# A mixture-of-experts stage with 14 blocks instead of 19, and its rows returned through SBUF instead of DRAM

**Profile.** The page is one execution under the profiler, slowest core; times in us unless marked ns, Lnnn a source line. Parts: engine busy times, 40 slices in busy tenths (PEclk is TensorE's granted clock), DMA queues, the critical chain, the costliest instruction groups (busy, mean ns, idle before and its releaser), DMA issues.

```text
span 2227.1 us, 24788 instructions
## 1 busy us (share of the span) xinstructions
PE 2088.1 (94%) x9230; PEld 1332.9 (60%) x9230; DVE 1177.5 (53%) x2107; ACT 455.9 (20%) x944; POOL 133.7 (6%) x175
## 2 busy tenths in 40 slices
PE   9999798999999999998999999999999999999882
PEld 4445445888888745444787588878855333333330
DVE  2785655766676523387787377776446221221114
ACT  2226530110000011225112454411010100000003
POOL 1000000000000000000000143300000010000000
PEclk9999899999999999999999999999999999999986
DMA  8127503322131313211122000042445999999995
GB/s 264 62 99 284 203 1 68 112 96 76 40 140 67 119 39 113 67 47 39 38 91 99 1 2 1 2 154 77 169 198 208 396 425 426 427 425 426 427 393 230
DMA packets 98605, 364.72 MB, mean 164 GB/s; under 512 B 9500, under 2 KB 18129, under 8 KB 86705
## 3 DMA queue, kind: packets, MB, share of 16 engines
q1 hardware_dynamic: 88929, 340.62, 39.9%
q0 software_dynamic: 9456, 22.38, 2.9%
q10 hardware_dynamic: 96, 0.08, 0.0%
HBM read 357.01 MB, written 17.57 MB: 168 GB/s over the span
## 4 chain that ended last, share of the span: by engine, by line
PE 79%; DVE 13%; DMA 4%; issue 2%; ACT 2%; SPq 0%; DVEq 0%; ACTq 0%; POOLq 0%
PE bank L768 52%; PE bank L1587 9%; PE bank L1580 6%; DMA mem<-in_w_up 3%; PE bank L834 3%; PE bank L1259 2%; PE bank L1010 1%; PE bank L1561 1%; PE bank L879 1%; PE bank L1599 1%; DVE mem L2211 1%; DVE mem L1714 1%; DVE mem L1709 1%; DVE mem L1713 1%; DVE mem L1710 1%
## 5 line engine op out<-in xcount | busy, mean ns | idle before, releaser
L768 PE MATMUL bank<-mem 128*128 128x256 f32 (+7 forms) x5048 | 1337.8, 426 | 18.5 <-ACT mem L2649 9.5
L768 PEld LDWEIGHTS bank<-mem 128*128 128x128 f32 (+2 forms) x5048 | 927.5, 190 | 382.7 <-issue 257.5
L1587 PE MATMUL bank<-mem 128*64 128x512 f32 x1152 | 261.9, 610 | 22.4 <-DMA mem<-in_w_up 10.0
L2649 ACT ACTIVATE mem<-bank 128x512 f32<-128x512 f32 (+4 forms) x277 | 140.3, 506 | 315.7 <-PE bank L768 152.3
L1587 PEld LDWEIGHTS bank<-mem 128*64 128x64 f32 x1152 | 84.1, 140 | 190.2 <-issue 178.5
L2585 DVE TENSOR_TENSOR mem<-mem,bank 128x512 f32<-128x512 f32 x19 | 13.1, 691 | 267.5 <-PE bank L1587 174.4
L834 PE MATMUL bank<-mem 128*128 128x128 f32 (+1 forms) x740 | 118.3, 291 | 35.2 <-DVE mem L1869 13.9
L834 PEld LDWEIGHTS bank<-mem 128*128 128x128 f32 (+1 forms) x740 | 86.5, 145 | 89.8 <-DVE mem L1869 39.4
L1580 PE MATMUL bank<-mem 128*128 128x512 f32 x288 | 127.0, 596 | 4.1 <-ACT mem L2965 4.1
L2783 ACT ACTIVATE mem<-bank 128x512 f32<-128x512 f32 (+1 forms) x62 | 36.3, 586 | 459.5 <-PE bank L768 457.7
L1580 PEld LDWEIGHTS bank<-mem 128*128 128x128 f32 x288 | 53.5, 189 | 73.7 <-issue 68.4
(11 more groups left out here) (377 smaller groups left out, 1747.4 us busy)
## 6 DMA issues: line engine op xcount, KB each, us to landing
mem<-in_w_gate SPq DMA_DIRECT2D x35, 2048.0 KB, 23.2
mem<-in_w_up SPq DMA_DIRECT2D x35, 2048.0 KB, 25.3
mem<-in_w_down SPq DMA_DIRECT2D x34, 2048.0 KB, 26.7
mem<-in_w_in SPq DMA_DIRECT2D x18, 2048.0 KB, 7.8
mem<-in_w_ada SPq DMA_DIRECT2D x12, 2048.0 KB, 8.3
mem<-in_w_out SPq DMA_DIRECT2D x4, 2048.0 KB, 14.3
mem<-in_w_ple_gate SPq DMA_DIRECT2D x2, 2048.0 KB, 7.8
mem<-in_w_br_att SPq DMA_DIRECT2D x2, 2048.0 KB, 9.2
```

Source lines behind the costliest of these rows:

```text
L768: last = pe.matmul(o, l, r, start=(i == 0), stop=(i == len(pairs) - 1))
L1587: last_ = pe.matmul(o[here, :], lhs[:, k, here], w[:, k, cols], start=(k == 0), stop=(k == kk - 1))
L2649: C(act.activation(dst, src, ACT.Copy), act_free)
```

**Old kernel.**

| what | value |
|---|---|
| profiled execution, its own time | 2228.89 us |
| its span | 2227.1 us |
| PE busy | 2088.1 us (94%) |
| DVE busy | 1177.5 us (53%) |
| DMA, bytes moved | 364.72 MB |
| DMA rate in slices 32 to 38 of 40 | 425, 426, 427, 425, 426, 427, 393 GB/s |
| twin products (L1587) PE | 1152 instructions, 261.9 us busy |
| single products (L1580) PE | 288 instructions, 127.0 us busy |
| chain that ended last | PE 79%, DVE 13%, DMA 4% |

**Reference program.**

```python
def hier_moe(h, w_route_grp, w_route_exp, w_gate, w_up, w_down):
    ...  # one group of 8 experts per token, then 2 experts in it: e_idx, gates
    def expert_block(args):                  # 128 gathered rows, one expert
        xb, e = args
        hb = jax.nn.silu(xb @ w_gate[e]) * (xb @ w_up[e])
        return hb @ w_down[e]
    yb = lax.map(expert_block, (xs, blk_e)).reshape(rows, D)
    yb = yb * gate_buf[:, None].astype(yb.dtype)
    out = jnp.zeros((n_tok + 1, D), yb.dtype).at[tok_buf].add(yb)[:n_tok]

# in second_block
    y = hier_moe(h, ...)
    x = layer_norm(alpha * x + (1.0 + gt2) * y, ln_g[l, 1], ln_b[l, 1])
```

**Change tried.** Experts are now laid out as four singles, five twins, four blocks of four experts with 32 rows each ("quads") and one twin for the two fixed experts 30 and 31: 14 blocks, with 15 spare ones. The weight places are nine instead of ten. The gate weight of a row is gathered with its token and applied when the down product is evicted. The row is then put into the residual by a product with a one-hot matrix, and added there by the vector engine, for all four row tiles of x and both halves of the width. The scatter, its DRAM buffer, its read-back and the read-back of x are gone.

```diff
-SINGLES, TWINS, SPARE = 6, 13, 13
-MAIN = SINGLES + TWINS
+SINGLES, TWINS, QUADS, SPARE = 4, 5, 4, 15
+MAIN = SINGLES + TWINS + QUADS + 1
-ORDER_OF_KINDS = "TSTTSTSTSTSTTSTTTTT"
+ORDER_OF_KINDS = "TQSTQSTTQSTQST"
...
-        PLACES, SPARE_AT = 10, (0, 1, 2, 3, 4, 5)
+        PLACES = 9
...
                     for side, w in enumerate(ws):
-                        here = slice(side * HALF, side * HALF + HALF)
+                        here = slice(side * (P // len(ws)), (side + 1) * (P // len(ws)))
...
+            def rows_put(n):
+                pe.wait_ge(hot_ready, results_before(n) // 2 + 4)
+                for half, y_taken in enumerate((y0_taken, y1_taken)):
+                    pe.wait_ge(y_taken, n + 1)
+                    for q in range(NT):
+                        before = results_before(n) + 4 * half + q
+                        if before >= 2:
+                            pe.wait_ge(added, before - 1)
+                        o = banks[7 if q % 2 == 0 else 5 + half]
+                        pe.matmul(o[:, :], block_hot[:, q, :], yb[:, 0, half * 512:half * 512 + 512],
+                                  start=True, stop=True).then_inc(put, 1)
...
+            def last_rows_put():
+                pe.wait_ge(last_hot_ready, NT)
+                pe.wait_ge(added, results_before(MAIN - 1))
+                pe.wait_ge(y0_taken, MAIN)
+                pe.wait_ge(y1_taken, MAIN)
+                for q in range(NT):
+                    for half in range(2):
+                        pe.matmul(banks[(7 + 2 * q + half) % 8][:, :], last_hot[:, q, :],
+                                  yb[:, 1, half * 512:half * 512 + 512], start=True, stop=True).then_inc(last_put, 1)
...
                     expert_product(banks[5 + half][:, :], hbT, wd, slice(half * 512, half * 512 + 512), EFF // P)\
                         .then_inc(y_full, 1)
+                rows_put(n)
...
+                for q in range(NT):
+                    ts((block_hot, last_hot)[mine][:, q, :], const("iota"), float(q * P), slot_row[:, b:b + 1],
+                       ALU.add, ALU.is_equal).then_inc((hot_ready, last_hot_ready)[mine], 1)
                 for half, y_taken in enumerate((y0_taken, y1_taken)):
                     dve.wait_ge(y_full, 2 * n + half + 1)
-                    tt(yb[:, n % 2, at_], banks[5 + half][:, :], gate_rows[:, 1, at_], ALU.mult).then_inc(y_taken, 1)
+                    stt(yb[:, mine, at_], banks[5 + half][:, :], slot_gate[:, b:b + 1], gate_rows[:, 1, at_],
+                        ALU.mult, ALU.mult).then_inc(y_taken, 1)
+                for half in range(2):
+                    for q in range(NT):
+                        dve.wait_ge(put, before + 4 * half + q + 1)
+                        o = x[:, q, half * 512:half * 512 + 512]
+                        tt(o, o, banks[7 if q % 2 == 0 else 5 + half][:, :], ALU.add).then_inc(added, 1)
...
             for q in range(NT):
-                dve.wait_ge(x_grown, q + 1)
-                dve.wait_ge(y_back[q], 16)
-                V(stt(tail_y, y_of[:, 2 * q, :], gate_of[0][:, q:q + 1], x[:, q, :], ALU.mult, ALU.add))
-                V(stt(x[:, q, :], y_of[:, 2 * q + 1, :], gate_of[1][:, q:q + 1], tail_y, ALU.mult, ALU.add), var_ready)
+                for half in range(2):
+                    dve.wait_ge(last_put, 2 * q + half + 1)
+                    o = x[:, q, half * 512:half * 512 + 512]
+                    V(tt(o, o, banks[(7 + 2 * q + half) % 8][:, :], ALU.add), var_ready if half else None)
...
-            def scatter(n):
-                pool.wait_ge(y0_taken, n + 1)
-                pool.wait_ge(y1_taken, n + 1)
-                pool.indirect_dma_start(out=y_rows, in_=yb[:, n % 2, :], in_offset=None, ...)
...
-            for q in range(NT):
-                pool.dma_start(y_of[:, 2 * q:2 * q + 2, :],
-                               y_rows.rearrange("(j q p) n -> q p j n", j=2, p=P)[q]).then_inc(y_back[q], 16)
...
-            sp.dma_start(x, x_rows.rearrange("(q p) n -> p q n", p=P)).then_inc(x_back, 16)
```

More of the change, by code:

```diff
@@ L61 @@
 BIG = -3e38
-SINGLES, TWINS, SPARE = 6, 13, 13
-MAIN = SINGLES + TWINS
+SINGLES, TWINS, QUADS, SPARE = 4, 5, 4, 15
+MAIN = SINGLES + TWINS + QUADS + 1
 BLOCKS = MAIN + SPARE
-HALF = P // 2
+FIRST_TWIN, FIRST_QUAD, FIRST_FIXED = SINGLES, SINGLES + 2 * TWINS, SINGLES + 2 * TWINS + 4 * QUADS
+HALF, QUARTER = P // 2, P // 4
 EMPTY = 4096
-ORDER_OF_KINDS = "TSTTSTSTSTSTTSTTTTT"
-TWIN_ORDER = (MAIN - 1, *range(SINGLES, MAIN - 1))
-SEQUENCE = [TWIN_ORDER[ORDER_OF_KINDS[:i].count("T")] if kind == "T" else ORDER_OF_KINDS[:i].count("S")
-            for i, kind in enumerate(ORDER_OF_KINDS)]
+ORDER_OF_KINDS = "TQSTQSTTQSTQST"
+BLOCKS_OF_KIND = {"S": range(SINGLES), "T": (MAIN - 1, *range(SINGLES, SINGLES + TWINS)),
+                  "Q": range(SINGLES + TWINS, MAIN - 1)}
+SEQUENCE = [BLOCKS_OF_KIND[kind][ORDER_OF_KINDS[:i].count(kind)] for i, kind in enumerate(ORDER_OF_KINDS)]
 SEQUENCE += range(MAIN, BLOCKS)
@@ L182, in build @@
     SC1 = [nc.dram_tensor("relative_bias_lines", (P, DIFF_H, 640), F32, kind="Internal").ap(),
-           nc.dram_tensor("x_rows", (SEQ, D), F32, kind="Internal").ap(),
-           nc.dram_tensor("expert_rows", (2 * SEQ, D), F32, kind="Internal").ap()]
-    bias_line, x_rows, y_rows = SC1
+           nc.dram_tensor("x_rows", (SEQ, D), F32, kind="Internal").ap()]
+    bias_line, x_rows = SC1
     with ExitStack() as ctx:
@@ L391, in build @@
         S5["tmp"] = place(A0 + 20480 + D, SEQ)
-        PLACES, SPARE_AT = 10, (0, 1, 2, 3, 4, 5)
-        PLACE_AT = [work - NT * D if i is None else work + i * SLOT for i in (8, 5, 2, 6, 3, 7, 0, 1, 4, None)]
-        M0 = work + (PLACES - 1) * SLOT
+        PLACES = 9
+        PLACE_AT = [work + i * SLOT for i in (8, 5, 2, 6, 3, 7, 0, 1, 4)]
+        M0 = work + PLACES * SLOT
         at = [M0]
@@ L415, in build @@
         row_turned = place(PLACE_AT[8] + 2 * D, 2, KD, P)
-        y_of = place(PLACE_AT[6], 2 * NT, D)
-        assert PLACE_AT[7] == PLACE_AT[6] + SLOT
-        ln_rows, tail_y = place(PLACE_AT[8], 2, D), place(PLACE_AT[8] + 2 * D, D)
+        rows_at = N_CONST + 384
+        block_hot = place(rows_at, NT, P)
+        slot_row, slot_gate = place(rows_at + NT * P, BLOCKS), place(rows_at + NT * P + 32, BLOCKS)
+        assert NT * P + 64 <= N_ROWS
         logit = moe(NT, 36)
@@ L429, in build @@
         count, place_in = moe(2 * NT), moe(2 * NT)
-        gate_of = [moe(NT), moe(NT)]
+        gate_all = moe(2 * NT)
+        gate_of = [gate_all[:, 0:NT], gate_all[:, NT:2 * NT]]
         token_key = moe(2 * NT)
@@ L442, in build @@
         ge = flat_T[:, 1024:1024 + 2 * NT * (BLOCKS + 1)].rearrange("p (a b) -> p a b", a=2 * NT)
-        in_block = flat_T[:, 1672:1672 + 2 * NT * BLOCKS].rearrange("p (a b) -> p a b", a=2 * NT)
+        in_block = flat_T[:, 1288:1288 + 4 * NT * BLOCKS].rearrange("p (a j b) -> p a j b", a=2 * NT, j=2)
         both_and_none = flat_T[:, 768:768 + (NT + 1) * 32].rearrange("p (a b) -> p a b", a=NT + 1)
@@ L453, in build @@
         pairs_of = place(M0 + 3 * D, EXPERTS, EXPERTS)
-        assert BLOCKS == EXPERTS
-        ints = ctx.enter_context(nc.sbuf_tensor("ints", [P, 2 * BLOCKS + 3], I32))
+        assert BLOCKS <= EXPERTS
+        ints = ctx.enter_context(nc.sbuf_tensor("ints", [P, BLOCKS + 3], I32))
         slot_token = ints[:, 0:BLOCKS]
-        slot_to = ints[:, BLOCKS:2 * BLOCKS]
-        order_i = ints[:, 2 * BLOCKS:2 * BLOCKS + 2]
-        spare_i = ints[:, 2 * BLOCKS + 2:2 * BLOCKS + 3]
+        order_i = ints[:, BLOCKS:BLOCKS + 2]
+        spare_i = ints[:, BLOCKS + 2:BLOCKS + 3]
         banks = [ctx.enter_context(nc.psum_tensor(f"bank{i}", [P, 512], F32)) for i in range(8)]
@@ L630, in members @@
                 return (b,)
-            if b < MAIN:
-                return (SINGLES + 2 * (b - SINGLES), SINGLES + 2 * (b - SINGLES) + 1)
-            return (EXPERTS + b - MAIN,)
+            if b < SINGLES + TWINS:
+                return tuple(FIRST_TWIN + 2 * (b - SINGLES) + i for i in range(2))
+            if b < MAIN - 1:
+                return tuple(FIRST_QUAD + 4 * (b - SINGLES - TWINS) + i for i in range(4))
+            return tuple(range(FIRST_FIXED, EXPERTS)) if b == MAIN - 1 else (EXPERTS + b - MAIN,)
         uses = [(n, kind, m) for n in range(BLOCKS) for kind in ("gate", "up", "down") for m in members(SEQUENCE[n])]
@@ L651, in build @@
             holds[at_] = i
-        assert not {6, 7, 8, 9} & {place_of_load[load_of[u]] for u in main_uses if u[0] == MAIN - 1}
+        last_places = {place_of_load[load_of[u]] for u in main_uses if u[0] == MAIN - 1}
+        tail_place = min(set(range(PLACES)) - last_places)
+        SPARE_AT = [i for i in range(PLACES) if i != tail_place][:6]
+        ln_rows = place(PLACE_AT[tail_place], 2, D)
+        last_hot = place(PLACE_AT[tail_place] + 2 * D, NT, P)
         for i in range(n_main, len(moe_loads)):
@@ L657, in build @@
             holds[at_] = i
```

(154 more changed lines are left out.)

3 lines of the change are left out of this document (removed).

**Predicted.** The prediction took the weight stream to bound the expert stage; the last down product near 2203 us and a tail of about 27 us gave a span near 2230 us. It predicted 2235 us, range 2213 to 2255.

**Effect.** Run time went up by 1.2%.

The changed kernel takes 2257.5 us, the median of four runs (2251.7 to 2258.11), where the kernel before took 2229.91 us on the same chip. The ratio is 1.0115 with a 95% interval of 1.0104 to 1.0127: slower by 26 to 28 us. The execution profiled took 2257.24 us, its span is 2255.3 us.

A forecast was written before the change was run, and what follows sets the result against it.

The forecast's parts named there:

- The stream bounds the stage, at 426 GB/s: Expert stage: bound by its weight stream, 4.9 us per 2 MB matrix, with PE, 97% busy, only just keeping pace.
- A quad's product costs PE what a twin's costs: Expert stage on PE: a quad's gate and up were taken to cost the same 14 us as a twin's.
- A block with its one-hot products takes 31 us of PE: First 13 blocks: 23.4 us for a single, plus 7 us of one-hot products and about 1 us of waiting on adds.
- The PE work behind the last quad, at most 72.5 us as its parts were given: After the last quad's final matrix: down product 7 us (up to 10), rows 8, single with rows 31.5, last twin 23.
- The tail of 27 us: From last down product to the end: 39 us become about 27, by a shorter wait and cheaper adds per row.
- The stream stalls some 8 us, in the second single and twin, and the last quad's final matrix lands near 2131 us: Weight stream: a quad's twelve loads take 59 us, nine places hold 44 us ahead, and expert 0 occupies three until the third block.
- The way to the other side that the prediction named: One-hot products fit into PE's waits for weights: last down product near 2188 us, time 2218 us; faster was given 0.36.
- The prediction allowed for this at the last quad only: Last quad's down product on PE: 7 us, up to 10 after a starved stretch at the low clock.

**Why the prediction was wrong.**

The main cause of the 27 us is where the quads stand in the order of blocks, above all what stands behind the last of them, made dearer by the return of rows on PE. With another order alone, in which expert 0 gives back its three places before the first quad and only a twin stands behind the last one, the changed kernel took 2240.0 us instead of 2257.5.

The way from before to after can be walked in four measured steps. Nine places instead of ten, in the kernel before: 2230.6 to 2236.5 us, +5.9. Then 14 blocks with quads in that better order (T S T Q S T Q S T Q S T Q T; T twin, S single, Q quad), rows still through DRAM: 2234.4 us, no difference that the intervals allow to tell. Then the order of the change (T Q S T Q S T T Q S T Q S T): 2248.7 us, +14.3. Then the one-hot return: 2257.5 us, +8.8. The blocks as such cost and brought nothing that could be measured: their weights come at 2 MB in 4.9 us, and the bytes are the same for 14 blocks and for 19.

In the changed kernel's own trace the same is read at two places. First, the stream loses 30 us before 1900 us (351 GB/s from 1727 to 1900 us, against 426 when full), where the kernel before lost 4. Second, when the last quad's last matrix has landed at 2157.3 us, PE has 71.1 us of work and the stream only 44.3 us of weights left. Had PE kept up with the stream, the last down product would have ended near 2157.3 + 44.3 = 2201.6 us, 13 us later than before the change; the 27 us that PE is behind make it 2228.4. The tail gives 12 us back: 13 + 27 - 12 = 28 us of span.

The four kernels with 14 blocks, read at the same two places, show what the order and the return do to each:

| order | return of rows | time, us | stream lost, 1727 to 1900 us | PE work behind the last quad's last matrix, less the weights left |
|---|---|---|---|---|
| of the change | one-hot | 2257.5 | 30 us | 71.1 - 44.3 = 27 us |
| better | one-hot | 2240.0 | 28 us | 39.6 - 29.5 = 10 us |
| of the change | DRAM | 2248.7 | 18 us | 55.2 - 44.3 = 11 us |
| better | DRAM | 2234.4 | 8 us | 33.5 - 29.5 = 4 us |

With the one-hot return the better order pays almost wholly at the end, 17 us against 2 us of stream. There the early loss stays, because the products end each block later and so free its places later: a single with its products keeps PE 31 us, and its three matrices are only 15 us of stream. With the return through DRAM the order pays 10 us of stream and 7 us at the end.

Point by point:

- The stream bounds the stage, at 426 GB/s: right for the rate, which the changed kernel reaches from 1900 us on, but behind the last quad PE sets the end. The Trainium skill, "DMA: Bandwidth & Descriptors", section Specifications, puts the ceiling of the SBUF side at 435 GB/s; the 426 and 427 GB/s of the traces agree, so there was little to win in the rate.
- A quad's product costs PE what a twin's costs: right. The 64 instructions of a quad's gate took 7.09 us, the 32 of a twin's 7.11 us. The Trainium skill, "TensorEngine Tiling (Array Packing)", section Theoretical Speedup, gives up to four times for a small dimension of at most 32; the trace agrees, as the four experts of a quad took 7.09 us where a single's down product, of the same size for its one expert, took 7.13 us.
- A block with its one-hot products takes 31 us of PE: right, 30.9 us for a single. Leaving the products and their adds out made the kernel 31 us faster, of 101 us of PE work; most of the rest had filled waits.
- The PE work behind the last quad, at most 72.5 us as its parts were given: right, 71.1 us. The tail of 27 us: right, 26.9 us.
- The stream stalls some 8 us, in the second single and twin, and the last quad's final matrix lands near 2131 us: this step failed. In all the stream lost 30 us before 1900 us, and the matrix landed at 2157.3 us, 26 us late. A stall of the size named is there, 8.6 us between 1830 and 1862 us, but in the first single, that of expert 0, and the twin behind it; at the second single and its twin, from 1929 us on, the stream is full (426 GB/s from 1900 to 2000 us). The first quad, at which the prediction put no stall, cost the stream another 20 us between 1727 and 1830 us. Expert 0 held three of nine places, so the first quad had six for its first eight matrices. Its four gate matrices were through by 1750 us, and no place came free until the first block's down product had ended at 1754 us; two up matrices later, none until the quad's gate product had ended near 1768 us. Both ends were late themselves: a wait of 5.8 us for the second block's rows, which the prediction did not count at all, stood ahead of them on PE. And the products had a part in it: with them and their adds left out, the stream lost 17 us up to 1900 us instead of 30.
- That shift went on to the end unchanged and is the error: the span was forecast near 2230 us and is 2255.3 us, the time 2235 us (2213 to 2255) and is 2257.5 us. Of the 5 us between the two forecasts about 2 are the difference of time and span in the kernel before (2228.89 and 2227.1 us); the other 3 have no term in the prediction.
- The way to the other side that the prediction named, products that hide in waits, held for most of the 101 us: some 70 of them cost no time. Of the 31 us that counted, 15 came ahead of the last quad's last matrix, which landed at 2141.9 us with the products left out, and 15.6 us were the products of two blocks behind it, where nothing waits.

What stays open is how the 14 to 17 us of the order divide between its start and its end: the division above is read from traces, and no run changed one end alone.

**What to carry to other kernels.**

When a stream of weights through a few places sets the time, fewer blocks on the compute engine can buy nothing, as here; count instead, for each block, how many matrices must be there before it can finish, how many places are free at that moment, and what releases the next one. A block that needs more matrices than there are places should not come while prefetched data for a later block occupy some of them (10 us of stream here with the return through DRAM, 2 us with the one-hot return), and not near the end: behind the last such block the compute engine should have no more work than the stream has bytes. A buffer kept in SBUF to save a round trip is paid for by the place that it takes: one place fewer means one matrix later, 4.9 us of stream, and cost 5.9 us in the kernel before.

**What the runs showed of the hardware that was not expected.**

A moved product delayed a gather. The product that makes the row lists was put behind the first gate product instead of into its middle. The second block's gather was issued at 1729.66 us instead of 1726.87 us; in the changed kernel PE stood still 5.8 us for it, where in the kernel before it came in time. The later issue is 2.8 us of that. The gather also took longer, 11.5 us from its issue to PE's start against at most 9.1 us in the kernel before, while the transfers ran at 421 GB/s instead of 248; no run put the product back alone. Shown are first the issue, then PE's transposes, in the kernel after:

```profile
1729.66 1.01 POOL L3135 DMA_INDIRECT mem<-x_rows,ints  x1 [17.47 <-DVE ints L2579]
...
1741.18 1.97 PE L1570 MATMUL bank<-mem 128*128 128x128 f32 x8 [5.76 <-DMA mem<-x_rows,ints]
...
1744.69 9.11 PE L1596 MATMUL bank<-mem 128*64 128x512 f32 x32 [0.69 <-ACT mem L3036]
```

The last row also shows what follows a wait: the same 32 instructions that took 7.11 us at a granted clock of 1.0 took 9.11 us at 0.78. Over all kernels, the product after a wait of 10 to 16 us took 8.4 to 10.1 us instead of 7.1; in the kernel before, near its end, waits of 3.3 us were followed by products of 9.9 to 10.0 us, one of them at 0.70. In the window from 1772 to 1782 us, in which PE did nothing, the granted clock was 0.53, close to the lower of its two levels, 1.2 of 2.4 GHz. The prediction allowed for this at the last quad only; in the changed kernel it happened six times, about 2 us each.
